# Issuing the transposes of normalised x from ScalarE's queue instead of SyncE's

## The edit

The function `turn`, unchanged in its body, moves from SyncE's program to ScalarE's, where it has the letter `T`. The order strings of all engines are written anew; they differ from the old ones in the place of this letter and in places where neighbouring letters are exchanged. In tiles 4 to 7 `T` stands after the exponentials (`ff`) and ahead of `guqcug` and the eight `h`.

```diff
 ORDERS = {
     "ACT": (
...
-        "babababababababhhhhhhhhovroswvrsowxabotixaebfvrscwgvrstiewfqosvrcxgxwtivresfcwohhhhghhhhtisvrcgeftiqsvrwcgewftivresfcqgw"
...
+        "babababababaTbabhhhhhhhhovroswvrsowxabotieafbxvrscwgvrstiewfqosvrcxgxwtivrTsefcwogthhhhhhhhisvrcgetfivsrqwcgewfivrtsecfq"
...
-        "sabtxiwexfvrsawbtiefqtiabixtxeecffugqcughhhhhhhhocgucogucougcougcugcugvrsvrwsawbvrsawbtievrsfwtievrfsqabtiwefvrsawbtievr"
...
+        "qvrsabtixwexfvrsawbtiefqtiabixtxeecffTguqcughhhhhhhhcgoucogucogucougcugcugvrsvrwsawbvrsawbtievrsfwtievrfsqabtiwefvrsawbt"
...
     "SP": (
...
-        "rrrrrrxrxrrxtxrrxroxroxroxrorrrrrrrrrrrrrxxrrxrtxrrxoxroxroxrorrrrrrrrrrrrrxxrrxtxrrxroxroxroxrorrrrrrrrrrrrrrrrrxroxrox"
...
+        "rrrxrxrrxxrrrxoxroxroxrorrrrrrrrrrrrrxxrrxrxrrxoxroxroxrorrrrrrrrrrrrrxxrrxxrrrxorxoxroxrorrrrrrrrrrrrrrrrrxroxroxroxror"
...
             elif k == "T":
                 if i >= TDMA and j == 0:
-                    put("SP", "t", i)
+                    put("ACT", "T", i)
...
+        def turn(i):
+            w.wait_ge("mb", count_of("Z", i - 2, 7))
+            w.wait_ge("x_norm", count_of("P", i, 3))
+            for s in range(4):
+                e.dma_start_transpose(out=hT[i % 2][:, :, s * 128:(s + 1) * 128], in_=xn_of(i, s)).then_inc(sems[f"d_turn{s}"], 16)
+
...
-                            "o": o_square, "1": load_x1, "2": c_tanh, "3": soft_abs, "4": soft_log})
+                            "o": o_square, "T": turn, "1": load_x1, "2": c_tanh, "3": soft_abs, "4": soft_log})
...
-        def turn(i):
-            w.wait_ge("mb", count_of("Z", i - 2, 7))
-            w.wait_ge("x_norm", count_of("P", i, 3))
-            for s in range(4):
-                e.dma_start_transpose(out=hT[i % 2][:, :, s * 128:(s + 1) * 128], in_=xn_of(i, s)).then_inc(sems[f"d_turn{s}"], 16)
...
-        in_turn(pl, "SP", {"c": load_constants, "x": load_x, "r": reload, "s": save, "t": turn, "k": keep_rows, "b": spread_rows, "g": load_gfin, "o": store})
+        in_turn(pl, "SP", {"c": load_constants, "x": load_x, "r": reload, "s": save, "k": keep_rows, "b": spread_rows, "g": load_gfin, "o": store})
```

More of the change, by code:

```diff
@@ L82 @@
     "ACT": (
-        "1324xxxxxxxxhhhhhhhhhcgcgcgcgvrsvrwscwgcgvrstiewvrstiecwffqgcgvrstievwrstiecffwqgcgvrstiewvrstiecfwfgqcgvrstiewvrstfewif"
-        "vsrqtisvrticgeeffcwwqgvrstiewvftserfiqcwgvrstievwfstreifaqbvtrsiewfwvtresfiqwabtsevrfivrswxawbtiexftqeifcgtieafbqxabxaba"
-        "babababababababhhhhhhhhovroswvrsowxabotixaebfvrscwgvrstiewfqosvrcxgxwtivresfcwohhhhghhhhtisvrcgeftiqsvrwcgewftivresfcqgw"
-        "tievrsfcwgtiecfqtigeiftsevfrqsvrabwowvrsowabtievrfswtievrfsqabtiwefvrsawbtievrfsqwtiaebfvrstiewfqvrsawbtiexfxvrsawbtiefq"
@@ L87 @@
-        "tiabixtxeecffugqcughhhhhhhhcogucogucougcougcugcugvrsvrwsawbvrsawbtievrsfwtievrfsqabtiwefvrsawbtievrsfqwtiaebfvrstiewfqvr"
-        "sabtxiwexfvrsawbtiefqtiabixtxeecffugqcughhhhhhhhocgucogucougcougcugcugvrsvrwsawbvrsawbtievrsfwtievrfsqabtiwefvrsawbtievr"
-        "sfqwtiaebfvrstiewfqvrsabtiwexfxvrsawbtiefqtiabitxeefcfxugqcughhhhhhohhcgucogucougcougcugcugvrsvrwsawbvrsawbtievrsfwtievr"
-        "fsqabtiwefvrsawbtievrsfqwtiaebfvrstiewfqvrsabtiwexfxvrsawbtiefqtiabixtxeceffugqcughhhhhhhhocgucogucougcougcugcugvrsvrwsa"
@@ L91 @@
-        "wbvrsawbtievrsfwtievrfsqabtiwefvrsawbtievrsfqwtiaebfvrstiewfqvrsabtiwefvrsawbtiefqtiabiteeffqcgucgucougcougcougcougcugcu"
-        "gababababababababoooo"
+        "1324xxxxxxxxhhhhhhhhhcgcgcgcgvrsvrwscwgcgvrstiewvrstiecwffqgcgvrstiewvrstiecffwgqcgvrstievwrstiecfwfgqcgvrstiewvrstfewif"
+        "vsrqtisvritcgeeffcwwqgvrstiewvftserfiqcwgvrstievfwsrtieafbqvrtsiewwfvrstieafwqbtsevrfivrswxawbtiexfqtiecfgtieafbqaxbxaba"
+        "babababababaTbabhhhhhhhhovroswvrsowxabotieafbxvrscwgvrstiewfqosvrcxgwxtivrTsefcwogthhhhhhhhisvrcgetfivsrqwcgewfivrtsecfq"
@@ new lines @@
+        "gtivwsrecfwgtiecfqtigeitfesfvrqsvrabwovrwsowabtievrfswtievrfsqabtiwefvrsawbtievrsfqwtiaebfvrstiewfqvrsabtiwexfxvrsawbtie"
+        "fqtiabixtxecefTgufqcguhhhhhhhhcgoucogucougcougcugcugvrsvrwsawbvrsawbtievrsfwtievrfsqabtiwefvrsawbtievrsfqwtiabefvrstiewf"
+        "qvrsabtixwexfvrsawbtiefqtiabixtxeecffTguqcughhhhhhhhcgoucogucogucougcugcugvrsvrwsawbvrsawbtievrsfwtievrfsqabtiwefvrsawbt"
+        "ievrsfqwtiabefvrstiewfqvrsabtiwexfxvrsabtweifqtiabitxeefcfxugqTcugchhhhhohhhgucogucogucougcugcugvrsvrwsawbvrsawbtievrsfw"
@@ L93 @@
+        "tievrfsqabtiwefvrsawbtievrsfqwtiabefvrstiewfqvrsabtiwexfxvrsabtweifqtiabixtxecefTgufqcguhhhhhhhhcgoucugocougcougcugcugvr"
+        "svrwsawbvrsawbtievrsfwtievrfsqabtiwefvrsawbtievrsfqwtiabefvrstiewfqvrsabtiwefvrsawbtiefqtiabiteeffqcgucugcougcougcougcou"
+        "gcugcugababababababababoooo"
     ),
     "DVE": (
-        "01425xnxnxnxdxnxnhxnxnndhhhdhhdhpgupbgubpgubpgubvsvsccpgubpgubvsicvsicpumbzgpomgzuobvsicvsipcumbzgpomgzuobvsicvsipcugbmm"
-        "zpozugbovsicvsGcisvmmzzosvpgiouibpccmmzguGbvsoczisoHvimmpczguvbscozsivoimmzzoyvsYcciovsimmczzosyYovivcscxnyiYxnmmzzopigi"
@@ L97 @@
[L97 to L104, removed]
@@ L105 @@
-        "NllONOONN"
+        "01425xnxnxndxnxxhnxnxndnhhhdhhdhpgupbgubpgubpgubvsvsccpgubpgubvsicvsicpumbzgpomgzuovbscivsipcgumbzpomzguobvsicvsipcgumbz"
+        "pomzguovbscivsGcisvmmzzosvpgioupbcciumbgGzvsocmizsovimHpczguvbsocsmizvoimmzvosyYcczvsioicmmzzosyYvvcioscxiynxYnmmzzoipog"
+        "iubmmzzooxyxnnYyYyYyYyYyYyYyYyYyYyYttttONvsttOcvsttNOcxNynOYNiyxnYvscpgubvstictmmzzsOvxpgncxNnuibsttvpcOugbNisvpgiusbvpm"
+        "mzguzbccsvpmizgucbsvpmcgzuibipmmzugbziisvmtzsmtztvOtcvNOsyNYccivsycYivsmmzyozYciovscivsyYmczmoizovsycYimmzvsozycoiYxxnvs"
@@ new lines @@
+        "ncyiYmmzzooyiixYnxnpgubammpzzgutb0otoTapgOutbtNTpaOgNutbtaTpOuNgbttaTpOuNgbapugbap1ugbavsvsccyYvscivsyYcivsmmzyozYciovsc"
+        "ivsyYmczmoizovsycYimmzvsozyxocnYixvsnciyYmmzzooiyixYnxnpgubmmpzuzgbtotoaaTpgOuNbttaTpOgNutbtaTpOgNutbtaTpOuNgbapugbapugb"
+        "avsvsccyYvscivsyYcivsmmzyozYciovscivsyYmczmoizovsycYimmzvsozycoiYxxnvsncyiYmmzzooyiiYxnpxungbmmpzuzgbtotoapaTOtNtgTuObpN"
+        "gutbtaaTpOgNutbtaTpOuNgbapugbapugbavsvsccyYvscivsyYcivsmmzyozYciovscivsyYmczmoizovsycYimmzvsozycoiYxxnvsncyiYmmzzooyiixY"
@@ L106 @@
+        "nxnpgubammpzzgutbotoaTpgOuNbttapTugObNttaTpOuNgbtatTpOuNgbapugbapugbavsvsccyYvscivsyYcivsmmzyozYciovscivsyYmczmoizovsycY"
+        "immzvsozycoiYvsciyYmmzzooiyiYmmpzzgupbougbotataTpOuNgbtatTpOuNgbtatTpOuNgbtatTpOugbNapugbapugbayYyYyYyYyYyYyYyYttttttOtt"
+        "NOllNOONN"
     ),
     "POOL": (
-        "wwww1wwrhrxxxxwxxxxwwwwwukhhuakaukhhaukwasrswrukhhaukwasrwsrukhhzaukzsarwwsrukhhzaukzsarsrukhhazukzwasrswrwsrzzsrukhhauk"
-        "zsarwzsrukzhshrazsrzzsrwmsrzzmswwrsrxmxzzukhazzxxwmmwwmmwmmwmmmmmllllosrlolsrlloxomxmsrukhasrllzyzyorxuxskshallrukohasru"
@@ L110 @@
-        "khayzsrukzyhasrukhayzyzsrukhaukhyzayzsrlyzlylolzrssromsrmsrzzmsrsrmzzsrmszzmxxsmzzxmxkhzkzhrrkohkohkohkohkkhhsrsrmsrsrms"
-        "rzzmsrsrmzzsrmszrzxmxsrmzzxmxkhzkzhokhkohkohkohkhkhsrsrmsrsrmsrzzmsrsrmzzsrmszrzmxxsrmzzxmkxhkzhzokhkohkohkohkhkhsrsrmsr"
-        "srmsrzzmsrsrmzzsrmszrzmxxsrmzzxmxkhzkzhokhkohkohkohkhkhsrsrmsrsrmsrzzmsrsrmzzsrmszzmsmzzmkzzhkhkohkohkohkohkkmmmmmmmmlll"
+        "wwww1wwrhrxxxwxxxxxwwwwwukhhuakaukhhaukwasrswrukhhaukwasrwsrukhhzaukzsrawwsrukhhazukzsarsrukhhazukwzsraswrwsrzzsrukhhuak"
@@ new lines @@
+        "aszrwzsrukzhshraszrszrmwzsrzzsmwwrsrxxmzzukhazzxxwmmwwmmwmmwmmmmmllllosrllosrlloxomxmsrukhasrllzyzyosxurxkshallrukohasru"
+        "ksharukyzhszyarukyzhasrukyzhaukyzhayzsrlyzlylolzrssromsrmsrzzmsrsrmzzsrmszzmxxsmzzxmxkhkzzhrrkohkohkohkohkkhhsrsrmsrsrms"
+        "rzzmsrsrmzzsrmszrzxmxsrmzzxmxkhkzhzkohkohkohkohkhkhsrsrmsrsrmsrzzmsrsrmzzsrmszrzmxxsrmzzmxkxhkzhzkohokhkohkohkhkhsrsrmsr"
+        "srmsrzzmsrsrmzzsrmszrzmxxsrmzzxmxkhkzzhkohkhokohkohkhkhsrsrmsrsrmsrzzmsrsrmzzsrmszzmsmzzmkzzhkhkohkohkohkohkkmmmmmmmmlll"
@@ L115 @@
     "SP": (
-        "cxxxxsssssxsssssrssrrsrsksrxxxsxsxxxssssbgtrxoxrxoxoxrorrrxxrotrxxxrorrrrrrrrrxoxorrrrrrrrrrrxxrrxtxrrxroxroxroxrorrrrrr"
-        "rrrrrrxrxrrxtxrrxroxroxroxrorrrrrrrrrrrrrxxrrxrtxrrxoxroxroxrorrrrrrrrrrrrrxxrrxtxrrxroxroxroxrorrrrrrrrrrrrrrrrrxroxrox"
-        "roxrorrrrrxoooo"
+        "cxxxxsssssxsssssrssrrsrsksrxxxsxxsxxssssbgrxoxrxooxxrorrrxxrorxxxrorrrrrrrrrxxoorrrrrrrrrrrxxrrxxrrrxoxroxroxrorrrrrrrrr"
+        "rrrxrxrrxxrrrxoxroxroxrorrrrrrrrrrrrrxxrrxrxrrxoxroxroxrorrrrrrrrrrrrrxxrrxxrrrxorxoxroxrorrrrrrrrrrrrrrrrrxroxroxroxror"
+        "rrrrxoooo"
     ),
```

## The computation

```python
def reference(x, c, ...):
    h = _rmsnorm(x, g_norm) * (1.0 + scale[:, None, :]) + shift[:, None, :]
    z = h @ w_in
    sc_b, sc_c, sc_v, sc_g, rg_v, rg_g, m_a, m_b = jnp.split(z, split_idx, axis=-1)
    u = _causal_dwconv(sc_c * sc_v, sc_conv_w, sc_conv_b)
    y_a = (sc_b * u * jax.nn.silu(sc_g)) @ sc_w_out
    v = _causal_dwconv(rg_v, rg_conv_w, rg_conv_b)
    y_rg = _rg_lru(v, rg_w_a, rg_b_a, rg_w_x, rg_b_x, rg_lambda)
    y_b = (y_rg * jax.nn.silu(rg_g)) @ rg_w_out
    merged = jax.nn.sigmoid(m_a + b_merge[0]) * y_a + jax.nn.sigmoid(m_b + b_merge[1]) * y_b
    x = x + gate[:, None, :] * (merged @ w_out)
    return _rmsnorm(x, g_final)
```

## Where the time went without the edit

| | |
|---|---|
| median of 3 runs | 1458.8 us (1458.4 to 1460.15) |
| the profiled execution: its time, and the span of its slowest core | 1463.01 us, 1461.2 us |
| busy, share of the span: TensorE, VectorE, ScalarE, GpSimd | 95%, 68%, 59%, 27% |
| granted TensorE clock, mean of each core | 0.994 to 0.996 |
| the chain that ended last: TensorE, VectorE, issue, DMA, ScalarE | 81%, 7%, 5%, 4%, 2% |

### Profiler output for the unedited kernel

One profiled execution on the slowest core, in us unless ns is written; L12 is line 12 of the kernel. 1 busy time (PEld: TensorE's weight loads), 2 busy tenths in 40 slices (PEclk: granted clock), 3 DMA queues, 4 the chain that ended last, 5 costly groups with the idle time before them and its releaser, 6 DMA issues.

```text
span 1461.2 us, 23468 instructions; the slowest of 8 cores (1452.8 to 1461.2 us)
## 1 busy us (share of the span) xinstructions
PE 1382.6 (95%) x6416; PEld 630.5 (43%) x6544; DVE 997.6 (68%) x1477; ACT 862.7 (59%) x1290; POOL 393.4 (27%) x615
## 2 busy tenths in 40 slices
PE   0799999999999999999999999999999999999996
PEld 0444444434444444444444444444444444444442
DVE  1458999831578997877587766877577775777514
ACT  2327689821557778862688437874488635873211
POOL 2233433332435662211122101221022211221013
PEclk9999999999999999999999999999999999999999
DMA  9999994968658346566445664376445774435611
GB/s 201 183 181 213 217 220 129 211 141 181 197 186 239 140 146 211 175 202 209 147 150 178 202 202 149 123 212 210 161 150 175 202 206 150 145 121 175 211 62 72
DMA packets 70327, 255.12 MB, mean 175 GB/s; under 512 B 30004, under 2 KB 30132, under 8 KB 50616
## 3 DMA queue, kind: packets, MB, share of 16 engines
q1 hardware_dynamic: 61208, 219.28, 46.2%
q0 software_dynamic: 8416, 32.25, 14.9%
q10 hardware_dynamic: 576, 2.10, 0.6%
HBM read 240.23 MB, written 39.33 MB: 191 GB/s over the span
## 4 chain that ended last, share of the span: by engine, by line
PE 81%; DVE 7%; issue 5%; DMA 4%; ACT 2%; POOL 1%; DVEq 0%; SPq 0%; ACTq 0%; another core or an unknown queue 0%; POOLq 0%
PE bank L762 54%; PE bank L865 9%; PE bank L859 7%; PE bank L879 7%; DVE vbuf_s L1202 2%; DMA sgb_s<-x 2%; PE bank L845 2%; PE bank L836 2%; DMA ring_s<-wm 1%; PE bank L808 1%; DVE gx_s L1257 1%; DMA ring_s<-wsc 1%; ACT hT_s L941 0%; DVE cmb_s L1228 0%; DVE ubuf_s L1164 0%
## 5 line engine op out<-in xcount | busy, mean ns | idle before, releaser
L762 PE MATMUL bank<-hT_s,ring_s 128*128 128x512 bf16 x3892 | 871.3, 379 | 11.6 <-DMA ring_s<-wm 2.8
L762 PEld LDWEIGHTS bank<-hT_s,ring_s 128*128 128x128 bf16 x3968 | 387.8, 98 | 477.1 <-issue 10.7
L1202 DVE SCALAR_TENSOR_TENSOR vbuf_s<-rbuf_s,cst_s,vbuf_s 128x512 f32<-128x512 f32 x240 | 192.1, 801 | 79.3 <-ACT rbuf_s L973 61.3
L1440 POOL TENSOR_TENSOR merged_s<-ubuf_s,gbuf_s 128x512 bf16<-128x512 f32 x56 | 83.5, 1491 | 205.2 <-DVE gbuf_s L1286 191.6
L865 PE MATMUL bank<-prg_s,ring_s 128*128 128x512 bf16 x588 | 137.8, 379 | 0.6
L950 ACT ACTIVATE pbuf_s<-bank 128x512 f32<-128x512 f32 x64 | 38.1, 596 | 143.5 <-PE bank L762 142.2
L1063 ACT ACTIVATE ubuf_s<-bank,prm_s 128x512 f32<-128x512 f32 x64 | 43.9, 686 | 110.5 <-PE bank L762 110.4
L987 ACT ACTIVATE vbuf_s<-bank,cst_s 128x512 f32<-128x512 f32 x80 | 62.1, 776 | 76.7 <-PE bank L762 72.2
L1278 DVE SCALAR_TENSOR_TENSOR ubuf_s<-ubuf_s,bank 128x512 f32<-128x512 f32 x64 | 43.7, 683 | 91.0 <-PE bank L859 90.9
L859 PE MATMUL bank<-pa_s,ring_s 128*128 128x512 bf16 x422 | 102.0, 381 | 0.5
L1257 DVE TENSOR_TENSOR_SCAN gx_s<-gx_s,hst_s 128x512 f32<-128x512 f32 x80 | 102.5, 1293 | 0.0
(11 more groups left out here) (163 smaller groups left out, 1797.6 us busy)
## 6 DMA issues: line engine op xcount, KB each, us to landing
ring_s<-wsc SPq DMA_DIRECT2D x83, 1024.0 KB, 6.0
ring_s<-wsc SPq DMA_DIRECT2D x48, 1088.0 KB, 5.1
xb_s<-x SPq DMA_DIRECT2D x59, 512.0 KB, 5.5
out<-vbuf_s SPq DMA_DIRECT2D x22, 512.0 KB, 7.1
ring_s<-wall POOLq DMA_DIRECT2D x8, 1024.0 KB, 48.0
wsc<-ring_s SPq DMA_DIRECT2D x8, 1024.0 KB, 12.5
ring_s<-wm POOLq DMA_DIRECT2D x6, 1088.0 KB, 13.4
wsc<-ring_s SPq DMA_DIRECT2D x6, 1088.0 KB, 8.4
```

Of the source, the lines that this page charges most:

```text
L762: ins = e.matmul(bk[:, :], lhsT=ws[:, o:o + 128], rhs=hT[i % 2][:, kc, :], start=(kc == 0), stop=(kc == 7))
L1202: e.scalar_tensor_tensor(out=v_, in0=rb_[:, t:t + TT], scalar=cst[:, C_RGW + 4 * j + t:C_RGW + 4 * j + t + 1], in1=v_, op0=ALU.mult, op1=A ...
L1440: e.tensor_tensor(out=merged_of(i)[:, j, :], in0=ubuf[u][:], in1=gbuf[u][:], op=ALU.add).then_inc(sems["merge"], 1)
```

## Timing with the edit

Change in run time: +2.1%.

The changed kernel takes 1493.21 us (median of 4 runs) against 1459.47 us before. The ratio is 1.0211, with a 95% interval of 1.0193 to 1.023: slower by 2.1%. The medians in this document are over all executions of a kernel, the ratios over those in which no die ran at a lower granted clock, here three of the four (1484.89 to 1494.57 us). In the profiled execution six cores have spans of 1473.7 to 1479.3 us and two of 1490.6 and 1492.8 us, while before all eight lay between 1452.8 and 1461.2 us. So there are two things to explain: some 20 us on every core, and about 15 us more on single cores, of which the slowest sets the time.

What follows compares the result with a forecast made beforehand. TensorE was taken to bound the kernel. Reloads 0 to -1, tiles 4 to 7 and tile 2 +0 to +1, tile 3 +1 to +2 us, about +1 us in all, gave 1459.8 us, range 1456 to 1467 us.

Steps and rivals of the forecast that it cites:

- the term for the hold: On ScalarE's queue: four transposes hold it as long as SyncE's, 5.47 us in a late tile, some 34 us over six tiles.
- the forecast for the case in which all of the hold reached TensorE: Whole kernel: if all 34 us of ScalarE's issue time reached TensorE, about 1493 us; nearly none was expected to.
- the cover: Tiles 4 to 7: seven PSUM banks carry TensorE about 12.4 us, bank readers come about 5.5 us later, inside that.
- the gain on SyncE's side: SyncE's queue: reloads no longer held behind the transposes give back at most about 1 us, entered as 0 to -1.
- the strongest other way: VectorE, fed by ScalarE, falls behind by more than the banks cover; TensorE loses about 2 us in six tiles, 1471 us.
- The rival that fell: All five engines: the rewritten orders lose the time, not ScalarE's issue; set up for the experiments, no chance given.

## Review

### Why the prediction was wrong

**The main cause.** The kernel became 2.1% slower because ScalarE's instruction stream stands still while it issues the four transposes of a tile, and because SyncE, freed of them, now issues a row load and weight reloads beside them. With SyncE held back the four took 5.66 us in tile 7 of core 3, an ordinary core, with SyncE free 10.18 us. In tiles 4, 5 and 7 of that core a hold of up to 7.55 us was free, one of 10 us cost TensorE 2 us. Against the kernel before, three runs put sizes to the parts: with the new orders but the transposes back on SyncE's queue the kernel took 0.33% less time than before; with the transposes on ScalarE and SyncE held back until they had landed, 0.25% more; with SyncE free, which is the change itself, 2.11% more (measured at another time than the other two). So the orders gave 0.33%, the bare hold, with SyncE's standing still in it, cost 0.58% of the time before (some 8 us), and letting SyncE's issues run beside it another 1.86% (some 27 us).

**Wrong: the term for the hold.** This is the step that failed first. The prediction took the issue time that the transposes have on SyncE's queue, 5.47 us in a late tile, and put the same on ScalarE's. Measured on core 3 it was 8.7 to 13.0 us in the six tiles, 62.6 us in all where 34 us were expected. With SyncE standing still beside them they took 5.5 to 6.7 us in five of the six. The 5.47 us held for a queue that could not issue anything else meanwhile, and not for the instruction wherever it is issued. The trace of before hinted at it: in tile 6 of core 3, where a reload had gone out 0.7 us ahead, the four took 8.83 us, against 5.42 us in tile 7. The sum of 34 us was low even for SyncE's queue: on the core it was read from, the six tiles add up to 39.55 us. That the forecast for the case in which all of the hold reached TensorE, about 1493 us, is nearly the time measured is chance: the hold was 62.6 us on core 3, and that core lost 17.5 us by it.

**Right as a mechanism, too large as a limit: the cover.** It was said that seven banks carry TensorE over about 12.4 us, so that bank readers delayed by the hold still come in time. In tile 7 TensorE ran on for 11.4 us after the hold began, near that figure, and then lost 2.1 us: 0.42 us until the first bank was read, the rest while ScalarE and VectorE caught up. The last of these gaps ends 12.5 us after the hold. But a hold is free only up to about 8 us (an estimate: 10.18 us less the 2.1 us lost in tile 7; 9.98 less 1.9 and 11.20 less 2.9 us in tiles 4 and 5), since the late readers still have to catch up behind it. By the prediction's limit of 12.4 us even the true hold of 10 us would have counted as free. It put tiles 2 and 4 to 7 at 0 to 1 us together and tile 3 at 1 to 2 us; beside the run with the transposes back on SyncE, core 3's TensorE lost 12.1 us more in the former and 3.7 us in the latter (stretches of 50 to 70 us around each turn). That is 15.7 of the 17.5 us between the two spans.

**Wrong: the gain on SyncE's side has no price.** The prediction asked what reloads could give back by starting earlier (about 1 us), and not what they collide with. The loads that now go out earlier are the larger part of the loss (1.86%, against 0.58% for the bare hold). In tile 7 of the changed kernel a row load is issued together with the first transpose, and the first reload 2.9 us after it.

**Too small: the strongest other way.** VectorE falling behind past the banks' cover was named, for 2 us in each tile and 1471 us. On an ordinary core the loss is of that order, 17.5 us and not 12: core 3 has 1473.7 us, against 1456.2 us with the transposes back on SyncE. But the time is that of the slowest core, and in tile 5 two cores met a hold of 18.8 and 23.0 us. On the latter one transpose alone took 15.99 us to issue, TensorE stood 13.3 us, and that core's span is 1492.8 us. With SyncE held back no core's span in the profiled execution passed 1466.6 us. Why one transpose takes 16 us on one core and 5.1 us at most on core 3 stays open; the reload issued 2.9 us into core 6's hold was slow as well, 21.1 us to landing against a median of 5.3 us on core 3.

**The rival that fell.** The orders of all five engines were rewritten together with the move. With the old orders and only the issue moved to ScalarE the kernel was 2.49% slower, so the orders are not the loss.

**That standing still suffices.** With SyncE issuing and ScalarE merely waiting for the landing, at the same place, the kernel was 0.88% slower than before. Over core 3's six tiles the holds and the spans go together: no hold 1456.2 us, 40.2 us of it 1459.6, 55.6 us 1470.8, 62.6 us 1473.7. The length of the holds is not all: with the old orders 61.9 us went with 1488.2 us.

**Two queues beside each other.** The four transposes on ScalarE's queue took 5.66 us with SyncE's queue held back and 10.18 us beside its loads. The Trainium skill, page "DMA: Bandwidth & Descriptors", section "Issuing engines are not separate DMA queues", says that DMAs started from the scalar, sync or gpsimd queue run on the same 16 DMA engines and interleave. These traces fit that, without showing the interleaving itself. The same section calls the saved issue time "usually small relative to the DMA itself". Here the measurement differs: one transpose takes 1.2 to 1.3 us to issue at best, of a median of 4.0 us from its issue to its landing in the kernel before. No run here shows by which part of the DMA path the stretching comes about.

### What to carry to other kernels

An issue time read on one queue holds for what that queue lets run beside it; before moving a DMA to another engine's queue, ask what its old queue will now issue at the same time, and look for a place in the trace where the two already overlap. A compute engine that issues slow DMAs stands still for them, so compare the hold, at its stretched size, with what the PSUM banks cover at that point, less the time that the delayed readers need to catch up: here a cover of 11.4 us carried a hold of some 8 us. And with several cores the slowest sets the time, so a hold with a long tail costs more than its median.

### What the runs showed of the hardware

- On core 3 of the changed kernel a reload of about 1 MB takes 0.32 us of SyncE's queue to issue (median of 131), and the seven that go out during the holds of tiles 4 to 7 take 0.32 to 0.33 us as well. A DMA transpose takes 1.2 to 1.3 us at best, and up to 5.1 us on that core beside such loads. So only the transpose's issue stretches here, not the reload's.
- While core 6's ScalarE was held in tile 5, the DMA engines moved little and yet counted as busy. The hold lasts from 804.19 to 827.21 us; stretches of that core up to 8 us into it, from there to just behind its end, and the 5 us after (length, busy us and instructions of PE, PEld, DVE, ACT, POOL, then the granted clock, the busy share of the DMA engines, GB/s):

```profile
800.00:812.00 12.00, 11.89 (x55) 5.42 (x56) 2.82 (x5) 3.69 (x7) 2.89 (x4) 1.00 0.92 232
812.00:829.00 17.00, 3.74 (x18) 1.60 (x17) 0.91 (x2) 1.61 (x3) 0.00 (x0) 0.75 1.27 89
829.00:834.00 5.00, 5.00 (x13) 1.70 (x13) 4.78 (x7) 3.67 (x6) 1.01 (x2) 0.50 1.26 99
```

  They moved 89 GB/s in the second stretch, against 232 GB/s in the first, with a busy share of 1.27 against 0.92.
- The last of these lines shows TensorE's granted clock at 0.50, the 1.2 GHz level (1.00 is the 2.4 GHz one), for the 5 us after TensorE had stood idle 13.26 us. Thirteen matmuls fit into them; eight matmuls took 3.57 us there and 1.89 us elsewhere, so the idle time cost more than its own length.
